# A hybrid attention block: maxima of the next head behind the value products of a unit

## What was changed

In the plan, the two steps MX and MW of a unit stand behind its V step in place of between S and V. The steps "ND" (parts 2 and 3 of a finished accumulation's normalisation, on VectorE) keep their place before V.

```diff
@@ -174,13 +174,14 @@
         if maxima:
             i = (u - 3) // 2
             plan += [("ND", n, part) for n in due for part in (2, 3)]
-            plan += [("MX", h + 1, i), ("MW", h + 1, i)]
         v = e - LAG
         if 0 <= v < total:
             plan.append(("V", v))
             if v % nu in closes:
                 k = closes[v % nu]
                 pending.append((e + {0: 3, 1: 4}.get(k, 2), 6 * (v // nu) + k))
+        if maxima:
+            plan += [("MX", h + 1, i), ("MW", h + 1, i)]
         if more and u in (0, 1) and (h, u) != (0, 0):
             plan.append(("MQ", h + 1, u))
         if more and u in (21, 25):
```

## The program it belongs to

```python
o_cmp, p_cmp = compressed_attention(q, kc, vc, scale)
sel_idx = select_blocks(p_cmp, s_len)
o_slc = selected_attention(q, k_s, v_s, sel_idx, scale)
o_win = window_attention(q, k_w, v_w, scale)
...
# each branch, per head:
sc = einsum(q, k) * scale           # masked with -1e30
p  = softmax(sc)                    # exp(sc - row maximum) / row sum
o  = einsum(p, v)
```

## Where the time went without the edit

| | before |
|---|---|
| time, median of 3 (us) | 937.76 (937.34 to 938.78) |
| profiled execution: time, span (us) | 937.52, 935.7 |
| TensorE busy, of the span | 896.5 us, 96% |
| VectorE busy | 520.3 us, 56% |
| ScalarE busy | 394.9 us, 42% |
| VectorE busy, 400 to 500 us | 83.42 us of 100 |
| ScalarE busy, 400 to 500 us | 73.09 us of 100 |
| granted TensorE clock, mean | 0.999 |

### One profiled run, no edit

How to read it: one execution, slowest core, us unless ns; L and a number is a source line. 1 busy time by engine, 2 the same in 40 slices (tenths; PEclk the granted TensorE clock), 3 DMA queues, 4 the chain that set the end, 5 groups by cost and what they waited for, 6 DMA issues and landing times.

```text
span 935.7 us, 14442 instructions
## 1 busy us (share of the span) xinstructions
PE 896.5 (96%) x5585; PEld 739.4 (79%) x5593; DVE 520.3 (56%) x1090; ACT 394.9 (42%) x793; POOL 215.0 (23%) x213
## 2 busy tenths in 40 slices
PE   2799999999999999999999999999999999999997
PEld 2478999789999777777777776788888888887885
DVE  3652273369665497797797796732223122237454
ACT  6742232522223467767768768621111111133221
POOL 3369812111002102212212212245551000000000
PEclk9999999999999999999999999999999999999999
DMA  9946042041010000000000001333232111133222
GB/s 300 338 161 92 7 114 69 1 95 46 1 47 2 1 1 1 2 1 1 2 1 1 1 1 35 79 103 95 74 96 60 48 46 44 53 128 136 90 90 90
DMA packets 61156, 59.69 MB, mean 64 GB/s; under 512 B 10240, under 2 KB 53824, under 8 KB 61072
## 3 DMA queue, kind: packets, MB, share of 16 engines
q1 hardware_dynamic: 58832, 54.13, 20.1%
q0 software_dynamic: 2000, 4.54, 1.8%
q10 hardware_dynamic: 256, 0.09, 0.0%
HBM read 52.92 MB, written 5.24 MB: 62 GB/s over the span
## 4 chain that ended last, share of the span: by engine, by line
PE 88%; ACT 4%; DVE 3%; DMA 2%; POOL 1%; issue 1%; SPq 0%; DVEq 0%; another core or an unknown queue 0%; POOLq 0%; ACTq 0%
PE bank L1723 41%; PE win_max L1723 24%; PE slc_max L1723 20%; PE bank L1726 4%; DMA xs<-in_x 1%; POOL cld L648 1%; DVE mx L1518 1%; ACT phi L846 1%; DMA cld<-in_c_im 1%; DVE mx L1525 1%; ACT pt L846 0%; ACT q L846 0%; ACT yt L846 0%; ACT osb L846 0%; SPq L518 0%
## 5 line engine op out<-in xcount | busy, mean ns | idle before, releaser
L1207 DVE TENSOR_TENSOR plo<-pt,phi 128x512 fp32r<-128x512 f32 x192 | 110.1, 590 | 42.1 <-ACT phi L846 41.7
L846 ACT ACTIVATE pt<-bank 128x512 f32<-128x512 f32 (+1 forms) x208 | 100.3, 482 | 64.0 <-PE bank L1723 61.0
L1723 PE MATMUL bank<-q,k 128*128 128x512 f32 (+7 forms) x384 | 102.6, 348 | 1.6 <-ACT phi L846 1.4
L846 ACT ACTIVATE phi<-bank 128x512 fp32r<-128x512 f32 (+1 forms) x208 | 100.3, 482 | 0.0
L1723 PEld LDWEIGHTS bank<-q,k 128*128 128x128 f32 (+1 forms) x384 | 62.6, 190 | 12.6 <-ACT phi L846 4.2
L630 POOL TENSOR_TENSOR qa<-qa,otmp 128x256 f32<-128x256 f32 x32 | 26.2, 820 | 201.7 <-DVE otmp L1207 201.7
L1518 DVE TENSOR_REDUCE mx<-slc_max 128x1 f32<-128x128 f32 (+3 forms) x64 | 48.2, 752 | 11.7 <-PE slc_max L1723 9.7
L1723 PE MATMUL bank<-ht_lo,dhi 128*128 128x512 f32 x128 | 49.8, 389 | 0.0
L1723 PE MATMUL bank<-ht_hi,dlo 128*128 128x512 f32 x128 | 49.8, 389 | 0.0
L1723 PE MATMUL bank<-ht_hi,dhi 128*128 128x512 f32 x128 | 49.8, 389 | 0.0
L1723 PE MATMUL bank<-phi,vhi 128*65 128x512 f32 (+3 forms) x128 | 45.9, 359 | 1.1 <-ACT osb L846 0.9
(11 more groups left out here) (440 smaller groups left out, 2591.9 us busy)
## 6 DMA issues: line engine op xcount, KB each, us to landing
ada<-in_w_ada SPq DMA_DIRECT2D x16, 512.0 KB, 10.3
draw<-in_w_in SPq DMA_DIRECT2D x16, 512.0 KB, 4.0
wraw<-in_w_in SPq DMA_DIRECT2D x7, 1024.0 KB, 5.3
xs<-in_x SPq DMA_DIRECT2D x8, 512.0 KB, 8.5
gstage<-in_w_ada POOLq DMA_DIRECT2D x16, 256.0 KB, 3.0
oraw<-in_w_out SPq DMA_DIRECT2D x8, 512.0 KB, 6.6
xr<-in_x SPq DMA_DIRECT2D x8, 512.0 KB, 4.4
out<-yr SPq DMA_DIRECT2D x7, 512.0 KB, 2.9
```

The lines of the kernel that those rows point to most:

```text
L846: return nc.scalar.activation(o, i, fn, **kw)
L1207: return V.tensor_tensor(o, a, b, op)
L1723: return T.matmul(o, l, r, start=start, stop=stop, **kw)
```

## Measured

Slower: a run takes 1.2% more time than it did.

| | before | after |
|---|---|---|
| time, median (us) | 937.6 | 949.3 (948.42 to 949.38, 4 runs) |
| ratio, 95% interval | | 1.0118 (1.0105 to 1.0131) |
| profiled execution: time, span (us) | 937.52, 935.7 | 949.38, 947.5 |
| TensorE busy (us) | 896.5 | 901.9 |
| ScalarE busy, VectorE busy (us) | 394.9, 520.3 | 396.0, 521.5 |

A forecast was written before the change was run, and what follows sets the result against it. TensorE sets the time. Per head, new idle 1.6 us less 0.18 and 0.5 to 0.8 leaves +0.6 to +0.9, times seven 4 to 6.5; taking 5 us, it predicted 942.8 us, range 939 to 946.5.

The forecast's parts named there:

- Direction and main cause: Whole kernel: slower (chance 0.75), since V at u=9 and u=17 must wait for ScalarE's osb copy.
- The two terms it summed: V's osb waits per head: about 0.85 us idle for 0.18 at u=9, 0.76 for MW's listed 0.56 at u=17.
- the waits for VectorE's reductions into win_max: TensorE weight loads ahead of MW: 7.1 us of waits should mostly vanish, counted as 0.5 to 0.8 us per head.
- The step that failed: Sum over seven heads carrying maxima: old idle against new idle, +0.6 to +0.9 us per head, everything between S steps unchanged.
- some of it may be caught up where VectorE's queue now lags less: VectorE's queue: less lag may recover part of the 4 to 6.5 us loss, so 5 us was taken.
- both engines keep their order: ScalarE and VectorE: the order of their own work stays as it was; no size given.
- The way to the other side: osb waits short as ScalarE gets ahead, all 7.1 us of win_max waits return: 932 to 934 us; faster had chance 0.13.

## Afterwards

### Why the prediction was wrong

**Direction and main cause: right.** The change puts V, the product with the values, directly behind the scores of its unit, ahead of MX and MW, the scores from which the next head's maxima are taken. The prediction said that V must then wait for ScalarE's copy of the last accumulator in two units of each head where it opens a new one (u=9 and u=17). That wait is the main cause of the 11.7 us. With only these two units put back in the old order the kernel took 939.8 us instead of 949.3. With the new order kept and only the copies placed ahead of ScalarE's exponentials it took 943.1 us. TensorE's matmuls waited for the copy 0.9 us before and 10.9 us after. The trace of the kernel before already held a sample of it: its eighth head has no MX and MW, and there the weight loads of V waited 0.87 us for the copy at u=9 and 0.66 us at u=17; after the change they waited 1.11 to 1.12 and 0.88 us in each of the seven heads.

**The two terms it summed: right in size.** It expected about +0.67 us per head at u=9 (0.85 us idle in place of 0.18); measured +0.71. At u=17 it expected 0.76 us idle in place of a listed wait of 0.56 us, part of which lay behind running matmuls; measured +0.41. It expected the waits for VectorE's reductions into win_max to vanish; they fell from 7.1 to 0.8 us, which beyond u=17 gave back 0.24 us per head at u=13. Together 0.71 + 0.41 - 0.24 = 0.88 us per head, 6.2 us for seven heads, the upper end of the 4 to 6.5 us that it named.

**The step that failed** is the list of what costs time. The prediction named two units per head and took everything else as unchanged or better: "some of it may be caught up where VectorE's queue now lags less, so I take 5 us". The queue lagged more, and three further costs stood in no term of its sum:

- Behind u=17, +0.35 us per head, 2.4 us in all. The last reductions of a head read 1024 and 640 columns (1.22 and 0.81 us). They start later by V and by the wait for the copy: VectorE idles 0.84 us ahead of them, and the subtraction for u=18, queued behind them, is finished only when TensorE wants it. With MX and MW moved at u=17 alone this part is there (+0.33 us), with them put back at u=17 it is not (-0.01). What the same subtraction would do ahead of the small steps between them was not tried. The prediction said that both engines keep their order and took that for safety; a kept order also hands a late start on to all that stands behind.
- Up to u=7, +0.24 us per head, 1.7 us in all. Most of it is the same wait for a copy, in a third unit that the prediction did not count: V opens a new accumulator at u=3 and u=5 too. At u=3 the copy has long been made. At u=5 it ends only 0.05 us before V starts, in the second to the seventh head, and V starts 0.16 us later behind the scores than MX did, about 1 us in all. The rest is in how instructions join. Where S stands behind the short matmuls of MW, its first matmul occupies 0.32 us to the next start, where behind V it took 0.23:

```profile
438.51 0.19 PE L1724 MATMUL win_max<-cmpq,identb 128*128 128x64 bf16 x1
438.54 0.48 PE L1724 MATMUL bank<-q,k 128*128 128x512 f32 x1
438.86 0.40 PE L1724 MATMUL bank<-q,k 70*128 70x512 f32 x1
```

  These 0.09 us are lost behind every moved pair. At u=11 and u=15 nothing is left of them, since with V ahead of MX and MW the way from one S to the next is 0.08 and 0.10 us shorter (mean of the second to the sixth head); at u=7 it is only 0.04 shorter. The Trainium skill (TensorE: Matmul & The Clock Gate, section on LDWEIGHTS) says that a weight load takes time by its columns. The trace agrees as far as it goes: 0.14 us for 65 columns, 0.19 for 128 in the same type; but the bf16 loads of 128 columns take 0.10 us, so the type counts here too.
- In the first head about 1.1 us once, which is no effect of the change. TensorE's granted clock was at the lower level for most of 4 us behind its first wait for an exponential (the rows are in the last section). It is in the profiled execution after the change and not in the one before. It is also in that of the kernel with u=17 moved alone, which has the old order up to that unit: its V at u=8 of the first head stood 1.12 us behind the kernel before. The execution of the changed kernel with the highest mean clock (0.999) took 948.42 us, the three others (0.997) 949.2 to 949.4.

6.2 + 2.4 + 1.7 + 1.1 = 11.4 us, against a span longer by 11.8. The heads' figures are those of one head times seven.

**The way to the other side** (faster, because the osb waits turn out short) did not occur: they are the same 1.11 to 1.12 us at u=9 in all seven heads. ScalarE did not get ahead: its copy stands behind exponentials of scores that TensorE has only just made.

**ScalarE's part in numbers.** The copy at u=9 takes 0.59 us for 512 columns and starts 0.47 us after the start of the exponential ahead of it. The Trainium skill (ScalarE: Activation LUTs, What ACT_TABLE_LOAD costs) gives 186 ns + 0.833 ns per column without pointer operands, by which 613 ns is the estimate for 512 columns, and an overlap of about 93 ns between neighbours. The trace agrees nearly, with 0.59 us and an overlap of 0.12.

### What to carry to other kernels

Independent work that stands between two dependent steps of an in-order queue may look misplaced because it has a wait of its own; before moving it, find every unit in which the step behind it opens a buffer that another engine must first drain, and price those units alone. Take them from the waits in the program and not only from the list of waits in a profile: here the third such unit, u=5, stood in no list. A stretch that runs without the independent work, like the eighth head here, shows the price beforehand. Here 14 of 56 moves carried 9.5 of 11.7 us. Then follow what is fed by the moved work: if it starts a long operation on another engine, all that is queued behind that starts later as well, even in an unchanged order. If the order is wanted nevertheless, the drain should go ahead of the long work on its engine; that took back 6.2 us here, and the kernel stayed 5 us slower than with the old order.

### What the runs showed of the hardware

TensorE's granted clock fell in the stretch behind a wait of 1.25 us, in some executions of the same code only. TensorE had 0.03 us busy from 321.0 to 322.2 us after the change and 0.04 us in the same stretch before it. The rows show the next stretch, first of the kernel after, then of the one before (window: its length, then busy us with instructions of PE, PEld, DVE, ACT and POOL, then the granted clock, the DMA share and GB/s):

```profile
323.80:327.80 4.00, 4.00 (x21) 3.12 (x20) 2.32 (x6) 3.62 (x10) 1.26 (x1) 0.57 0.02 4
```

```profile
323.80:327.80 4.00, 4.00 (x29) 3.01 (x29) 3.21 (x10) 3.32 (x10) 1.14 (x1) 1.00 0.02 4
```

After the change the engine got 0.57 of full speed over these 4 us, so most of them at the lower of its two levels (1.2 in place of 2.4 GHz), and ran 21 matmuls where it otherwise ran 29. It cost about 1.1 us. With u=17 moved alone and with u=9 moved alone the code is the same up to this point, and the same stretch got 0.59 in the one and 1.00 in the other. That the wait brings the fall on is not shown.
